# Deferring the RMS row factor in the four dense feed-forward layers of a two-block transformer kernel

## The chip, the cores and the metric

The kernel runs on one core of a Trainium2 chip. The metric is device time in microseconds (us): the median of three runs of the kernel before the change is 1970.35 us (1969.31 to 1970.43).

Engine names are those of the profile: PE multiplies matrices, PEld loads its weights, DVE is the vector engine, ACT the scalar engine, POOL the general-purpose one, SP issues most transfers.

## The reference, cut to what matters

There are 256 tokens of width 1024. A first block of two layers (mixer and mixture of experts) is followed by a second block, which has the dense layers that this case is about. Cut to its core, it computes:

```python
def rms_norm(x, g):
    x32 = x.astype(jnp.float32)
    y = x32 * lax.rsqrt(jnp.mean(x32 * x32, axis=-1, keepdims=True) + NORM_EPS)
    return (y * g.astype(jnp.float32)).astype(x.dtype)

def swiglu(h, w_gate, w_up, w_down):
    return (jax.nn.silu(h @ w_gate) * (h @ w_up)) @ w_down

for layer in range(2):
    x = x + 0.5 * swiglu(rms_norm(x, ffn_pre_norm[layer]), ...)     # dense layer, D_FF = 2816
    h = rms_norm(x, mix_norm[layer])
    x = x + (attention mixer if layer == 0 else convolution mixer)(h)
    x = x + 0.5 * swiglu(rms_norm(x, ffn_post_norm[layer]), ...)    # dense layer
return rms_norm(x, final_norm)
```

The factor rsqrt(mean(x*x)) is one number for each token (a row of x). It commutes with a matrix product over the width: (r*x) @ W = r * (x @ W).

## The kernel before, in words

All weights stream from memory in units of 1 MB (128 x 2048 numbers), through a ring of three slots. SP loads a unit into `RAW`; ACT copies it, rounded, into `HI` (L811); DVE writes the rest `RAW - HI` into `LO` (L1234). Activations are split in the same way (`XTH`/`XTL`, `CTH`/`CTL`, `HH`/`HL`), and PE makes every product three times (L340 to L342: high by high, high by low, low by high). The order on each engine is written out by hand and the engines wait for each other by semaphores; an engine executes its own queue in order. A slot's `HI` and `LO` may be overwritten when PE has used the unit (`w_used`), its `RAW` may be loaded again when `LO` is written (`w_split`).

A dense layer (`swiglu` on PE, `ffn` on every engine) has 11 chunks of 256 hidden columns. Each chunk takes three units: gate (48 products of 256 columns into PSUM bank 0), up (48 more, bank 1) and down (24 products of 512 columns into the accumulator `Y`). PE runs gate(0), up(0), gate(1), up(1), down(0), gate(2), up(2), down(1) and so on. ACT computes `SG = silu(bank 0)` (L903); DVE computes `HT = SG * bank 1` (L1374); ACT and DVE split `HT` into `HH` and `HL` (L917, L1243), on which down waits. Behind each unit that PE has used, ACT and DVE split one unit further on (`split`).

Between layers stands a hand-over. DVE adds the result to the residual stream, one tile of 128 tokens after the other (`residual`, L1323). ACT takes the sum of squares of each tile (`squares`, L872) and the square root (L873). DVE inverts it and multiplies the rows (`rms`, L1330) into `XN`. PE transposes `XN` (L402) into the four PSUM banks, after eight products of which nothing is used (`keep_awake`, L412; 32 of them ahead of the first dense layer). ACT scales with the norm's weight into `XTH` (L849), DVE makes `XTL` (L1272), and PE can start on gate(0), bank by bank. When a hand-over begins, one weight unit is split already (gate(0)); `split(2)` behind the `scaled` call on ACT and DVE splits the two units up(0) and gate(1).

The four dense layers start after a layer norm at 963 us of the span (the first), after the attention mixer at 1283 us (the second), directly after the second at 1477 us (the third), and after the convolution mixer at 1774 us (the fourth). In the first, DVE also computes the angles of the rotary embedding behind its `split(2)` (L1670 to L1688).

Of the kernel before, what the change touches and what calls it, by code (L numbers as in the profile page):

```python
# [23 lines left out]
P = 128  # L24
# [30 lines left out]
def build_kernel(nc, a, out):  # L55

    with ExitStack() as ctx:
# [65 lines left out]
        rt_full r_dve r_act gt_ready gt_sb  # L123
        h_mul h_gb h_hi h_lo
        cq_act cq_done rope_cs rope_act q_ev qt_full sgw_tp vn_ready sgo_ready mix_full
        conv_done""".split()
# [178 lines left out]

        TMP = [ar(512 * j, 512) for j in range(4)]

        CSB = [ar(2048 + 512 * z, 2, S) for z in range(2)]
# [5 lines left out]
        def _(pe):  # L314
# [8 lines left out]
            def read(b):  # L323

                pe.wait_ge(p_free[b], n.uses[b])
# [88 lines left out]
            def renewed(products=8):  # L414
# [3 lines left out]
                transposes(XN, "xn_ready", (k - 1, k))  # L418

            def fresh(k):  # L420

                if k % 2 == 0:
                    pe.wait_ge(p_free[k // 2], xt_uses[k // 2])
# [31 lines left out]

            def ffn(chunks, peel):
                def gate_up(i=0, uses=None, first=False):
                    if uses is None:
                        claim(0)
                    else:  # L460
                        pe.wait_ge(p_free[0], uses + i)
                    cols_T(0, i, new=first)
                    if first:
                        read(1)
                    else:
                        pe.wait_ge(s["h_mul"], n.next("hm") + i)
                    cols_T(1, i)

                def down(i, start, stop):
                    pe.wait_ge(s["h_lo"], n.next("h") + i)  # L470
# [7 lines left out]
                yclaim(1)  # L478
                down(0, True, False)
# [7 lines left out]
                n.uses[0] += loops  # L487
# [3 lines left out]
                n.next("hm")  # L491
                down(0, False, True)

# [26 lines left out]
            def swiglu(peel=0):  # L520
                for _ in ffn(D_FF // UC, peel):
                    pass
# [144 lines left out]

            renewed(32)
            swiglu()
            renewed()  # L670
            for j in range(7):
# [99 lines left out]
            out_rows()  # L771
            renewed()
            swiglu()
            renewed()
            swiglu()
            renewed()
            for j in range(12):
# [4 lines left out]
            out_rows()  # L782
            renewed()
            swiglu(peel=1)
# [4 lines left out]
        def _(act):  # L789
# [86 lines left out]
            def rms(g, then=SILU_SET):  # L876
# [22 lines left out]
            def ffn(chunks, peel, gated):  # L899
                def gate(i=0):  # L900
                    used(i)

                    act.activation(SG[:, :], PB[:, 0, :], ACT.Silu).then_inc(p_free[0], 1)  # L903
                    split(1, i)
# [17 lines left out]

                gate()
                up()
# [13 lines left out]
                if gated:  # L938
                    n.n["hg"] += loops - 1
                for j in range(1 + loops, chunks - 1):  # L940
                    gate()
                    up()
                    hidden(last=j == chunks - 2)
# [150 lines left out]

            rms(70)
            ffn(D_FF // UC, 0, False)
# [91 lines left out]
            mixer_out()  # L1188
            rms(70 + 32)
            ffn(D_FF // UC, 0, False)  # L1190
            rms(70 + 8)
            ffn(D_FF // UC, 0, False)
# [14 lines left out]
            mixer_out()  # L1207
            rms(70 + 40)
            ffn(D_FF // UC, 1, False)
# [5 lines left out]
        def _(dve):  # L1215
# [103 lines left out]
            def residual(scale):  # L1319

                for t in range(NT):
                    tile_done(t)
                    dve.scalar_tensor_tensor(out=X[:, t, :], in0=Y[:, t, :], scalar=scale, in1=X[:, t, :],  # L1323
                                             op0=ALU.mult, op1=ALU.add).then_inc(s["x_sum"], 1)
# [41 lines left out]
            def ffn(chunks, peel, layer=None):  # L1366

                gated = layer is not None

                def mul(i=0):  # L1370

                    if n.at("hh"):
# [18 lines left out]
                def gate(i=0):  # L1391
                    used(i)
                    split(1, i)

                def hidden(i=0, down=True, last=False):
# [8 lines left out]
                    elif down:  # L1404
                        split(1, i)

                gate()
                used()
# [20 lines left out]
                n.n["hh"] += loops - 1  # L1429
                n.n["hm"] += loops - 1  # L1430
                for j in range(1 + loops, chunks - 1):
                    gate()
                    up(0, j + 1)
                    hidden(last=j == chunks - 2)
# [230 lines left out]

            rms(70)

# [21 lines left out]
            ffn(D_FF // UC, 0)  # L1689
            residual(0.5)  # L1690
            rms(70 + 16)
# [111 lines left out]
            residual(1.0)  # L1803
            rms(70 + 32)
            ffn(D_FF // UC, 0)
            residual(0.5)
            rms(70 + 8)
            ffn(D_FF // UC, 0)
            residual(0.5)
            rms(70 + 24)  # L1810
# [29 lines left out]
            residual(1.0)  # L1840
            rms(70 + 40)
            ffn(D_FF // UC, 1)
            residual(0.5)
            dve.wait_ge(s["fin_in"], 16)
# [145 lines left out]
```

## Time and profile before

| what | value |
|---|---|
| median of three timed runs | 1970.35 us |
| the profiled execution (its span; the page gives no other time for it) | 1975.8 us |
| PE busy | 1865.2 us, 94% of the span |
| DVE busy | 1069.1 us, 54% |
| ACT busy | 851.7 us, 43% |
| mean transfer rate | 162 GB/s |

The profiled execution is 5.45 us (0.3%) longer than the median of the timed runs. An engine that is busy 94% of the span sets the time almost everywhere; what the others do matters where PE stands still, which is between layers. The granted PE clock is given as a share of full speed: 1.00 is 2.4 GHz, 0.50 is 1.2 GHz.

### The profile page before, as it was taken

The numbers are of one execution on the slowest core, as the hardware profiler recorded it, in microseconds if no ns is written. First come the engines' busy times: TensorE is split into PE (matmuls) and PEld (weight loads), VectorE is DVE, ScalarE is ACT, GpSimd is POOL, SyncE is SP. The second block draws the span as 40 slices with busy tenths as digits, with TensorE's granted clock in tenths as the row PEclk, the third lists the DMA queues.
The fourth block names the chain that finished last, engine by engine and source line by source line (L and its number), as shares of the span: only waits on it lengthen the run. The fifth ranks groups of instructions, "written<-read, shape, count | busy, mean of one in ns | idle before, by whom it ended". The sixth has DMA issues, their size and how long they took to land.

```text
span 1975.8 us, 31053 instructions
## 1 busy us (share of the span) xinstructions
PE 1865.2 (94%) x12912; PEld 1735.0 (88%) x12912; DVE 1069.1 (54%) x1024; ACT 851.7 (43%) x885; POOL 107.3 (5%) x119
## 2 busy tenths in 40 slices
PE   5998899999897899999999998999999999999998
PEld 5996789999796799999899988789989998989997
DVE  3675745555655745555744455454445445655544
ACT  3635333344455334433444356454344344434443
POOL 4151200000200200000000000000000000000000
PEclk8989999999898899999999999999999999999999
DMA  7431465555441365555565544155555554545552
GB/s 239 150 107 64 129 203 182 189 190 180 147 143 43 107 214 191 187 178 187 155 192 182 180 148 155 54 169 179 184 170 176 185 191 150 192 149 172 190 186 91
DMA packets 241250, 320.12 MB, mean 162 GB/s; under 512 B 10015, under 2 KB 215130, under 8 KB 240922
## 3 DMA queue, kind: packets, MB, share of 16 engines
q1 hardware_dynamic: 239114, 309.35, 48.7%
q0 software_dynamic: 2064, 9.73, 1.5%
q8 instruction: 54, 0.88, 0.2%
q14 instruction: 18, 0.15, 0.0%
HBM read 317.98 MB, written 1.08 MB: 161 GB/s over the span
## 4 chain that ended last, share of the span: by engine, by line
PE 86%; DVE 6%; DMA 3%; ACT 3%; issue 2%; POOL 1%; SPq 0%; DVEq 0%; ACTq 0%; POOLq 0%
PE PB L340 19%; PE PB L341 18%; PE PB L342 18%; PE Y L340 9%; PE Y L341 8%; PE Y L342 8%; DMA RAW<-in_a_w_in 1%; DVE XTL L1243 1%; PE Y L549 1%; ACT HI L811 1%; DMA AR<-gate_scratch 1%; DVE ST L1297 1%; POOL AR L1922 1%; DVE XN L1294 0%; DMA RAW<-in_even_w_out 0%
## 5 line engine op out<-in xcount | busy, mean ns | idle before, releaser
L1234 DVE TENSOR_TENSOR LO<-RAW,HI 128x2048 fp32r<-128x2048 f32 (+1 forms) x297 | 670.2, 2259 | 548.8 <-ACT HI L811 548.7
L340 PE MATMUL PB<-XTH,HI 128*128 128x256 f32 x2896 | 827.9, 286 | 13.0 <-DVE XTL L1272 6.7
L341 PE MATMUL PB<-XTL,HI 128*128 128x256 f32 x2896 | 824.1, 285 | 0.0
L342 PE MATMUL PB<-XTH,LO 128*128 128x256 f32 x2896 | 823.8, 284 | 0.0
L811 ACT ACTIVATE HI<-RAW 128x2048 fp32r<-128x2048 f32 (+1 forms) x297 | 556.9, 1879 | 327.7 <-PE PB L342 260.6
L340 PEld LDWEIGHTS PB<-XTH,HI 128*128 128x128 f32 x2896 | 560.6, 194 | 20.2 <-DVE XTL L1272 7.9
L341 PEld LDWEIGHTS PB<-XTL,HI 128*128 128x128 f32 x2896 | 560.8, 194 | 2.5
L342 PEld LDWEIGHTS PB<-XTH,LO 128*128 128x128 f32 x2896 | 560.4, 193 | 0.0
L340 PE MATMUL Y<-HI,HH 128*128 128x512 f32 x560 | 220.9, 394 | 6.3 <-DVE HL L1243 6.3
L341 PE MATMUL Y<-LO,HH 128*128 128x512 f32 x560 | 220.4, 394 | 0.0
L342 PE MATMUL Y<-HI,HL 128*128 128x512 f32 x560 | 219.3, 392 | 0.0
L917 ACT ACTIVATE HH<-HT 128x512 fp32r<-128x512 f32 x70 | 44.2, 631 | 244.1 <-PE Y L342 234.5
L903 ACT ACTIVATE SG<-PB 128x512 f32<-128x512 f32 x76 | 45.4, 597 | 237.6 <-PE PB L342 237.6
L340 PEld LDWEIGHTS Y<-HI,HH 128*128 128x128 f32 x560 | 106.3, 190 | 27.7 <-issue 7.3
L342 PEld LDWEIGHTS Y<-HI,HL 128*128 128x128 f32 x560 | 106.1, 190 | 22.9
L341 PEld LDWEIGHTS Y<-LO,HH 128*128 128x128 f32 x560 | 106.4, 190 | 19.6
L1243 DVE TENSOR_TENSOR HL<-HT,HH 128x512 fp32r<-128x512 f32 x70 | 48.4, 692 | 132.8 <-ACT HH L917 132.8
L1374 DVE TENSOR_TENSOR HT<-SG,PB 128x512 f32<-128x512 f32 x76 | 52.3, 688 | 77.7 <-PE PB L342 77.5
L340 PE MATMUL Y<-HI,CTH 128*128 128x512 f32 x176 | 70.4, 400 | 9.1 <-DVE CTL L1243 9.1
L341 PE MATMUL Y<-LO,CTH 128*128 128x512 f32 x176 | 69.6, 395 | 0.0
L342 PE MATMUL Y<-HI,CTL 128*128 128x512 f32 x176 | 69.5, 395 | 0.0
L340 PE MATMUL PB<-HI,XTH 128*128 128x256 f32 (+1 forms) x208 | 60.5, 291 | 1.5 <-DVE XTL L1272 1.5
(303 smaller groups left out, 1510.8 us busy)
## 6 DMA issues: line engine op xcount, KB each, us to landing
RAW<-in_w_gate SPq DMA_DIRECT2D x32, 1024.0 KB, 5.4
RAW<-in_w_up SPq DMA_DIRECT2D x32, 1024.0 KB, 5.5
RAW<-in_w_down SPq DMA_DIRECT2D x32, 1024.0 KB, 5.0
RAW<-in_ffn_pre_w_gate SPq DMA_DIRECT2D x22, 1024.0 KB, 5.3
RAW<-in_ffn_pre_w_up SPq DMA_DIRECT2D x22, 1024.0 KB, 5.3
RAW<-in_ffn_pre_w_down SPq DMA_DIRECT2D x22, 1024.0 KB, 4.9
RAW<-in_ffn_post_w_gate SPq DMA_DIRECT2D x22, 1024.0 KB, 5.3
RAW<-in_ffn_post_w_up SPq DMA_DIRECT2D x22, 1024.0 KB, 5.3
```

The lines of the kernel that those rows point to most:

```text
L340: pe.matmul(out_ap, ah, bh, start=start, stop=False)
L341: pe.matmul(out_ap, ah, bl, start=False, stop=False)
L342: return pe.matmul(out_ap, al, bh, start=False, stop=stop)
L549: mm = pe.matmul(Y[:, m % 2, o:o + rhs.free_size()], lhs, rhs, start=True, stop=True)
L811: act.activation(HI[:, slot, 0:w], RAW[:, slot, 0:w], ACT.Copy).then_inc(s["w_hi"], 1)
L903: act.activation(SG[:, :], PB[:, 0, :], ACT.Silu).then_inc(p_free[0], 1)
L917: act.activation(CTH[:, 0:2, :] if last else HH[:, :, :], HT[:, :], ACT.Copy).then_inc(s["h_hi"], 1)
L1234: dve.tensor_tensor(LO[:, slot, 0:w], RAW[:, slot, 0:w], HI[:, slot, 0:w].bitcast(F32), ALU.subtract).then_inc(s["w_split"], 1)
L1243: return dve.tensor_tensor(lo, src, hi.bitcast(F32), ALU.subtract)
L1297: did(dve.bn_stats(ST[:, t, 6 * h:6 * h + 6], XN[:, t, h * 512:(h + 1) * 512]))
L1374: dve.tensor_tensor(HT[:, :], SG[:, :], PB[:, 1, :], ALU.mult).then_inc(s["h_mul"], 1)
L1922: pool.tensor_tensor(low, low, halves(KK, B)[0], ALU.mult).then_inc(s["m_low"], 1)
```

## The change

For the four dense layers (not for the mixers' norms, nor the final one), PE transposes the residual stream `X` as soon as it is summed, without the row factor. The factor is computed later: `squares` stands behind `scaled` on ACT. DVE writes it on a diagonal (`RDG`), PE multiplies this by a matrix of ones behind gate(0) (`row_factors`), which lays the 256 factors along the free axis in every partition, and ACT copies them to `RBC`. Each gate product is multiplied by `RBC` on DVE (`by_rows`) ahead of silu, which ACT now computes in place in `SG`. The up product isn't multiplied; instead the residual sum uses 0.5 times the factor, one for each row, in place of the constant 0.5. The `keep_awake` ahead of the first dense layer has 8 products in place of 32.

```diff
+            def renewed_raw():
+                keep_awake(8)
+                k = n.next("xs", NT)
+                transposes(X, "x_sum", (k - 1, k))
+
+            def row_factors():
+                pe.wait_ge(s["r_diag"], n.next("rdg"))
+                for t in range(NT):
+                    mm = pe.matmul(Y[:, 0, t * P:(t + 1) * P], ONES[:, :], RDG[:, t, :], start=True, stop=True)
+                mm.then_inc(s["r_full"], 1)
...
                     cols_T(0, i, new=first)
                     if first:
+                        if deferred:
+                            row_factors()
                         read(1)
...
-            renewed(32)
+            renewed_raw()
             swiglu()
...
@@ ACT
+            def rms_deferred(g):
+                scaled(g, None, XTH)
+                squares()
+                table(SILU_SET)
+                split(2)
...
+                    if gated:
+                        act.activation(SG[:, :], PB[:, 0, :], ACT.Silu).then_inc(p_free[0], 1)
+                    else:
+                        if first:
+                            act.wait_ge(s["r_full"], n.next("rf"))
+                            act.activation(RBC, Y[:, 0, 0:S], ACT.Copy).then_inc(s["r_row"], 1)
+                        act.wait_ge(s["g_row"], n.next("gr") + i)
+                        act.activation(SG[:, :], SG[:, :], ACT.Silu).then_inc(s["silu"], 1)
                     split(1, i)
...
@@ DVE
+            def rms_deferred(g):
+                scaled(g, None, XTH, XTL)
+                for t in range(NT):
+                    inverse(t)
+                    did(dve.tensor_scalar(ST[:, t, 11:12], ST[:, t, 15:16], 0.5, None, ALU.mult))
+                    dve.tensor_scalar(RDG[:, t, :], IDENT[:, :], ST[:, t, 15:16], None, ALU.mult)\
+                        .then_inc(s["r_diag" if t == NT - 1 else "rdg_first"], 1)
+                split(2)
...
+                def by_rows(i=0):
+                    g = SG[:, :].rearrange("p (j t) -> p j t", j=2)
+                    if n.at("hm"):
+                        dve.wait_ge(s["h_mul"], n.at("hm") + i)
+                    dve.tensor_tensor(g, PB[:, 0, :].rearrange("p (j t) -> p j t", j=2), bc(RBC.unsqueeze(1), 2, S), ALU.mult)\
+                        .then_inc(s["g_row"], 1)
...
                 def gate(i=0):
                     used(i)
+                    if not gated:
+                        by_rows(i)
                     split(1, i)
...
-            residual(0.5)
+            residual(None)
```

On ACT, at the hand-over ahead of the second dense layer (the others read alike), the kernel before has this order; L872 is the sum of squares, L855 a table load, `XTH` the scaled transposes, `HI` a half of a weight unit.

```order
L811 ACTIVATE HI<-RAW 128x2048 [waits w_used,raw_in2]
L855 ACT_TABLE_LOAD [waits w_used]
L872 ACTIVATE XN,ST<-X 128x1024 [waits x_sum]
L873 ACTIVATE ST<-ST,COLS 128x1 [waits act_chain]
...
L855 ACT_TABLE_LOAD
L849 ACTIVATE XTH<-PB,COLS,PV 128x256 [waits tp_full]
L849 ACTIVATE XTH<-PB,COLS,PV 128x256
...
L811 ACTIVATE HI<-RAW 128x2048 [waits w_used,raw_in0]
L811 ACTIVATE HI<-RAW 128x2048 [waits w_used,raw_in1]
L903 ACTIVATE SG<-PB 128x512 [waits w_used]
```

On ACT at the same place, the changed kernel has this order; L902 is the sum of squares, L944 the copy to `RBC`.

```order
L841 ACTIVATE HI<-RAW 128x2048 [waits w_used,raw_in2]
L885 ACT_TABLE_LOAD [waits w_used]
L879 ACTIVATE XTH<-PB,COLS,PV 128x256 [waits tp_full]
L879 ACTIVATE XTH<-PB,COLS,PV 128x256
...
L902 ACTIVATE XN,ST<-X 128x1024 [waits x_sum]
L903 ACTIVATE ST<-ST,COLS 128x1 [waits act_chain]
...
L885 ACT_TABLE_LOAD
L841 ACTIVATE HI<-RAW 128x2048 [waits w_used,raw_in0]
L841 ACTIVATE HI<-RAW 128x2048 [waits w_used,raw_in1]
L944 ACTIVATE AR<-Y 128x256 [waits r_full,w_used]
L946 ACTIVATE SG<-SG 128x512 [waits g_row]
```

The two sums of squares and the table load have moved from in front of `XTH` to between `XTH` and the two `HI` copies of up(0) and gate(1).

On DVE, behind those two units' `LO`, the kernel before goes on in this order; `LO` is the other half of a weight unit, `HT` the hidden product, `HL` its low half.

```order
L1234 TENSOR_TENSOR LO<-RAW,HI 128x2048 [waits w_hi] x2
L1234 TENSOR_TENSOR LO<-RAW,HI 128x2048 [waits w_hi,w_used]
L1374 TENSOR_TENSOR HT<-SG,PB 128x512 [waits h_lo,w_used]
L1234 TENSOR_TENSOR LO<-RAW,HI 128x2048 [waits w_hi,h_mul]
L1234 TENSOR_TENSOR LO<-RAW,HI 128x2048 [waits w_hi,w_used]
L1243 TENSOR_TENSOR HL<-HT,HH 128x512 [waits h_hi]
```

On DVE at the same place, the changed kernel has this order; L1431 is `by_rows`, the first of them for gate(0), the second for gate(1).

```order
L1279 TENSOR_TENSOR LO<-RAW,HI 128x2048 [waits w_hi] x2
L1431 TENSOR_TENSOR SG<-PB,AR 128x512 [waits h_mul,w_used,r_row]
L1279 TENSOR_TENSOR LO<-RAW,HI 128x2048 [waits w_hi]
L1440 TENSOR_TENSOR HT<-SG,PB 128x512 [waits h_lo,silu,w_used]
L1279 TENSOR_TENSOR LO<-RAW,HI 128x2048 [waits w_hi,h_mul]
L1431 TENSOR_TENSOR SG<-PB,AR 128x512 [waits h_mul,w_used]
L1279 TENSOR_TENSOR LO<-RAW,HI 128x2048 [waits w_hi]
L1288 TENSOR_TENSOR HL<-HT,HH 128x512 [waits h_hi]
```

One more instruction stands in front of the `LO` that follows each gate, and the second of them also stands ahead of the first `HL`.

## Rows read from the trace of the kernel before

**Rows 1.** The page, parts 1 and 4: busy time; the chain's shares.
```profile
PE 1865.2 (94%) x12912; PEld 1735.0 (88%) x12912; DVE 1069.1 (54%) x1024; ACT 851.7 (43%) x885; POOL 107.3 (5%) x119
...
PE 86%; DVE 6%; DMA 3%; ACT 3%; issue 2%; POOL 1%; SPq 0%; DVEq 0%; ACTq 0%; POOLq 0%
```

**Rows 2.** Chain of waits, second hand-over (start us, us, what).
```profile
1282.85 1.24 DVE X L1323
1284.11 1.16 ACT XN L872 x2
1285.29 0.30 ACT ST L873
...
1285.82 0.77 DVE XN L1330
1286.62 0.45 PE PB L402 x2
1287.10 1.03 ACT XTH L849 x2
...
1289.17 0.36 PE PB L340
```

**Rows 3.** Timeline of PE, second hand-over (start us, us, engine line op).
```profile
1282.65 1.97 PE L412 MATMUL PB<-XTH,CTH 128*128 128x512 f32 x8
...
1295.39 0.28 PE L342 MATMUL PB<-XTH,LO 128*128 128x256 f32 x1
1295.51 0.28 PE L340 MATMUL PB<-XTH,HI 128*128 128x256 f32 x1
```

**Rows 4.** Timeline of ACT, same hand-over.
```profile
1285.60 1.28 ACT L855 ACT_TABLE_LOAD   x1
...
1290.70 3.75 ACT L811 ACTIVATE HI<-RAW 128x2048 fp32r<-128x2048 f32 x2
```

**Rows 5.** Timeline of DVE, same hand-over.
```profile
1292.69 4.50 DVE L1234 TENSOR_TENSOR LO<-RAW,HI 128x2048 fp32r<-128x2048 f32 x2 [0.92 <-ACT HI L811]
```

**Rows 6.** Timeline of ACT, a table load in the attention mixer.
```profile
1214.46 1.28 ACT L855 ACT_TABLE_LOAD   x1
1215.76 0.38 ACT L1149 ACTIVATE AR<-PB 128x256 f32<-128x256 f32 x1
```

**Rows 7.** Timeline of PE, behind a stop in the convolution mixer.
```profile
1750.79 0.77 PE L340 MATMUL Y<-HI,CTH 128*128 128x512 f32 x1 [3.51 <-DVE CTL L1243]
```

**Rows 8.** Busy time by stretch: us, PE, PEld, DVE, ACT, POOL; PE clock; DMA.
```profile
1750.50:1754.00 3.50, 3.21 (x8) 2.56 (x9) 2.33 (x2) 1.11 (x1) 0.00 (x0) 0.51 0.02 7
...
965.50:972.30 6.80, 5.09 (x22) 4.72 (x23) 4.32 (x9) 5.88 (x10) 0.30 (x1) 0.50 0.65 179
```

**Rows 9.** Timeline of PE, gate(0) of the first dense layer.
```profile
969.74 0.41 PE L342 MATMUL PB<-XTH,LO 128*128 128x256 f32 x1
969.96 0.41 PE L340 MATMUL PB<-XTH,HI 128*128 128x256 f32 x1
```

**Rows 10.** Timeline of DVE, first dense layer, last step before down(0).
```profile
992.89 0.68 DVE L1243 TENSOR_TENSOR HL<-HT,HH 128x512 fp32r<-128x512 f32 x1
```

**Rows 11.** Timeline of PE, first product of that down(0).
```profile
993.83 0.47 PE L340 MATMUL Y<-HI,HH 128*128 128x512 f32 x1
```

**Rows 12.** Timeline of DVE, first hand-over and the rotary angles.
```profile
962.09 1.28 DVE L1308 SCALAR_TENSOR_TENSOR X<-XN,ST,LNB 128x1024 f32<-128x1024 f32 x1
...
965.12 1.20 DVE L1330 TENSOR_SCALAR XN<-X,ST 128x1024 f32<-128x1024 f32 x1
...
977.10 0.16 DVE L1670 CAST SM<-POS 128x2 f32<-128x2 int32 x1
...
979.68 2.29 DVE L1234 TENSOR_TENSOR LO<-RAW,HI 128x2048 fp32r<-128x2048 f32 x1
```

**Rows 13.** Timeline of ACT, first hand-over.
```profile
967.10 3.75 ACT L849 ACTIVATE XTH<-PB,COLS,PV 128x256 fp32r<-128x256 f32 x8 [0.92 <-PE PB L402]
...
976.60 0.60 ACT L903 ACTIVATE SG<-PB 128x512 f32<-128x512 f32 x1 [2.14 <-PE PB L342]
```

More of the change, by code:

```diff
@@ L124, in build_kernel @@
         h_mul h_gb h_hi h_lo
+        r_diag rdg_first r_full r_row g_row silu
         cq_act cq_done rope_cs rope_act q_ev qt_full sgw_tp vn_ready sgo_ready mix_full
@@ L306, in build_kernel @@
         TMP = [ar(512 * j, 512) for j in range(4)]
+        RBC, RDG = ar(0, S), ar(S, NT, P)
         CSB = [ar(2048 + 512 * z, 2, S) for z in range(2)]
@@ L454, in mem_outputs, with ffn @@
                 mm.then_inc(s["ao_full"], 1)
-            def ffn(chunks, peel):
+            def ffn(chunks, peel, deferred=False):
                 def gate_up(i=0, uses=None, first=False):
-                    if uses is None:
+                    if first:
+                        claim(0, counted=not deferred)
+                    elif deferred:
+                        pe.wait_ge(s["g_row"], n.next("gr") + i)
+                    elif uses is None:
                         claim(0)
@@ L478, in ffn @@
                 yclaim(1)
+                if deferred:
+                    pe.wait_ge(s["r_row"], n.next("rrow"))
                 down(0, True, False)
@@ L486, in ffn @@
                 n.n["hm"] += loops - 1
-                n.uses[0] += loops
+                if deferred:
+                    n.n["gr"] += loops - 1
+                else:
+                    n.uses[0] += loops
                 for j in range(1 + loops, chunks - 1):
@@ L491, in ffn @@
                 n.next("hm")
+                if deferred:
+                    n.next("gr")
                 down(0, False, True)
@@ L520, in swiglu @@
             def swiglu(peel=0):
-                for _ in ffn(D_FF // UC, peel):
+                for _ in ffn(D_FF // UC, peel, True):
                     pass
@@ L666, in _ @@
             moe(1)
-            renewed(32)
+            renewed_raw()
             swiglu()
+            n.next("xs", NT)
             renewed()
@@ L771, in _ @@
             out_rows()
-            renewed()
+            renewed_raw()
             swiglu()
-            renewed()
+            renewed_raw()
             swiglu()
+            n.next("xs", NT)
             renewed()
@@ L782, in _ @@
             out_rows()
-            renewed()
+            renewed_raw()
             swiglu(peel=1)
@@ L899, in ffn, with gate @@
             def ffn(chunks, peel, gated):
-                def gate(i=0):
+                def gate(i=0, first=False):
                     used(i)
-                    act.activation(SG[:, :], PB[:, 0, :], ACT.Silu).then_inc(p_free[0], 1)
+                    if gated:
+                        act.activation(SG[:, :], PB[:, 0, :], ACT.Silu).then_inc(p_free[0], 1)
+                    else:
+                        if first:
+                            act.wait_ge(s["r_full"], n.next("rf"))
+                            act.activation(RBC, Y[:, 0, 0:S], ACT.Copy).then_inc(s["r_row"], 1)
+                        act.wait_ge(s["g_row"], n.next("gr") + i)
+                        act.activation(SG[:, :], SG[:, :], ACT.Silu).then_inc(s["silu"], 1)
                     split(1, i)
@@ L921, in hidden @@
                         split(1, i)
-                gate()
+                gate(first=True)
                 up()
@@ L939, in ffn @@
                     n.n["hg"] += loops - 1
+                else:
+                    n.n["gr"] += loops - 1
                 for j in range(1 + loops, chunks - 1):
@@ L1188, in _ @@
             mixer_out()
-            rms(70 + 32)
+            rms_deferred(70 + 32)
             ffn(D_FF // UC, 0, False)
-            rms(70 + 8)
+            rms_deferred(70 + 8)
             ffn(D_FF // UC, 0, False)
@@ L1207, in _ @@
             mixer_out()
-            rms(70 + 40)
+            rms_deferred(70 + 40)
             ffn(D_FF // UC, 1, False)
@@ L1322, in residual @@
                     tile_done(t)
-                    dve.scalar_tensor_tensor(out=X[:, t, :], in0=Y[:, t, :], scalar=scale, in1=X[:, t, :],
+                    by = ST[:, t, 11:12] if scale is None else scale
+                    dve.scalar_tensor_tensor(out=X[:, t, :], in0=Y[:, t, :], scalar=by, in1=X[:, t, :],
                                              op0=ALU.mult, op1=ALU.add).then_inc(s["x_sum"], 1)
@@ L1368, in ffn @@
                 gated = layer is not None
+                def by_rows(i=0):
[4 more added lines that the diff above has]
+                        .then_inc(s["g_row"], 1)
                 def mul(i=0):
+                    if not gated:
+                        dve.wait_ge(s["silu"], n.next("si") + i)
                     if n.at("hh"):
@@ L1392, in gate @@
                     used(i)
+                    if not gated:
+                        by_rows(i)
                     split(1, i)
@@ L1405, in hidden @@
                         split(1, i)
+                if not gated:
+                    dve.wait_ge(s["r_row"], n.next("rrow"))
                 gate()
@@ L1430, in ffn @@
                 n.n["hm"] += loops - 1
+                if not gated:
+                    n.n["si"] += loops - 1
                 for j in range(1 + loops, chunks - 1):
@@ L1664, in _ @@
             layer_norm(None, None)
-            rms(70)
+            rms_deferred(70)
             dve.wait_ge(s["pos_in"], 16)
@@ L1803, in _ @@
             residual(1.0)
-            rms(70 + 32)
+            rms_deferred(70 + 32)
             ffn(D_FF // UC, 0)
-            residual(0.5)
-            rms(70 + 8)
+            residual(None)
+            rms_deferred(70 + 8)
             ffn(D_FF // UC, 0)
-            residual(0.5)
+            residual(None)
             rms(70 + 24)
@@ L1840, in _ @@
             residual(1.0)
-            rms(70 + 40)
+            rms_deferred(70 + 40)
             ffn(D_FF // UC, 1)
-            residual(0.5)
+            residual(None)
             dve.wait_ge(s["fin_in"], 16)
```

2 lines of the change are left out of this document (1 added, 1 removed).

## The prediction

> **What bounds the kernel now.** I read the page first. PE is busy for 94% of the span and has 86% of the chain that ends last [rows 1]; DVE and ACT have half their time free. So an instruction added to DVE or ACT in the middle of a dense layer costs nothing unless PE waits for it there, and the change is worth what it does at the four hand-overs. Next I read the chain through one of them, the second [rows 2]. From the last down product to the first gate product (1282.83 to 1289.17, 6.3 us) the path runs through residual 1.24, square 1.16, root 0.30, reciprocal, row multiply 0.77, transposes 0.45, `XTH` 1.03, then `XTL` up to PE's start. The change takes the square, the root and the row multiply out of it. Last I read the timelines of the three engines, for what is second there and for who waits behind the moved squares.
>
> **What the removal gives.** `X` of the second tile is complete at 1284.09, so the transposes could begin 2.5 us before 1286.62. But PE is still at the eight unused products: they run from 1282.65 to 1284.62 and are issued 0.226 us apart (1.97 less the last one's 0.39, over 7) [rows 3], so the first tile's eight transposes can't start before 1284.46. They take some 0.9 us (four pairs at half of the 0.45 that a pair takes with its tail [rows 2]), the second tile's first pair is done 0.4 us behind, at 1285.74, where it is 1287.0 now. So `XTH` starts at 1285.83 in place of 1287.10: 1.27 us gained, half of the 2.5, and gate(0) starts at 1287.90. gate(0) is paced by `XTH` and `XTL`, as now. It hands over to up(0) at 1295.51 now [rows 3], and would at 1294.24.
>
> **What the move costs: up(0)'s weights.** At a hand-over only gate(0)'s weights are split. ACT makes the `HI` of up(0) right behind `XTH`, from 1290.70 [rows 4], and DVE's `LO` follows from 1292.69, 4.50 for two [rows 5], so the first is done at 1294.96, only 0.5 us before PE takes it at 1295.51. That is all the slack there is. In the changed order both squares, both roots and a table load stand between. One square with its root is 1.48 us (1284.11 to 1285.59) [rows 2], and the load is 1.28 [rows 4]: 2 x 1.49 + 1.30 = 4.28 us with the gaps. ACT's times become: `XTH` from 1285.83, squares from 1289.43 (3.60 later, as `HI` follows now), table load 1292.45, `HI` 1293.75, first `LO` 1295.74 to 1298.00. PE can start up(0) at 1298.13 (0.13 from a DVE end to a PE start, as from `XTL` to 1289.17): 2.62 us later than now. `row_factors` are two products of 128 columns; the nearest row is two transposes in 0.45, and even at twice that they lie in this stop, since DVE has the diagonal by 1293.2. The copy to `RBC` (at most a 256-column `XTH`, 0.47) stands behind both `HI`s and holds up nobody on PE.
>
> At the ScalarE page of the Trainium skill (ScalarE: Activation LUTs, "What ACT_TABLE_LOAD costs") a switch of table sets has a drain of some 1.38 us beside the 1.28 of the load. This trace shows the load alone: it takes 1.28, and the next instruction starts 0.02 behind its end [rows 6]. By the page each hand-over would lose 1.38 more, 5.5 in all; I go by the row, and keep the page's version as a rival.
>
> **The clock.** In the changed kernel PE stands still from about 1294.8 to 1298.1, 3.3 us. In the trace the stop of 3.51 us before 1750.79 [rows 7] is followed by 3.4 us at 0.51 of full speed, the 1.2 GHz level [rows 8]. The stop of the present hand-over is in pieces of at most 1.5 us and the clock stays up. At the low level gate products start 0.22 apart (969.74, 969.96) [rows 9], at the high one 0.12 (1295.39, 1295.51) [rows 3]. So 3.4 us of low clock complete 16 products, which take 1.9 at full speed: 1.5 to 1.6 us lost. Bounds: 0 if the clock doesn't fall, and 3.1 if the low stretch is as long as the 6.8 us that the trace has before 972.3 [rows 8]. I take 1.6, the row with the most similar stop.
>
> **The second wait: down(0).** The first chunk's `HL` is made behind gate(1)'s `LO`. It ends at 993.57 [rows 10], and down(0) starts at 993.83 [rows 11], on it: no slack. `by_rows` (a 128x512 operation on DVE, 0.69 by the same-sized `HL`) now stands ahead of silu, hence ahead of `HI`, `LO` and `HL`. down(0) comes 0.65 us later. In later chunks `HL` is made behind the previous down, some 11 us ahead of its use, so there `by_rows`, the wait of silu for it, and of the hidden product for silu, are hidden under PE's products; if that cover were gone it would be 0.7 x 10 x 4 = 28 us, but nothing in the order takes it away. The residual sum with a scalar from memory is 0.0 to 0.06 longer (1.28 for L1308, 1.24 for L1323) [rows 2, 12]; I take 0.
>
> **Second, third and fourth layer:** 2.62 + 1.6 + 0.65 = 4.85 us each, 14.6 in all. The hand-overs of the third and the fourth read like that of the second, so one stands for three.
>
> **First layer.** No unused products are in the way here: eight are long over. `X` is complete at 963.37 in place of `XN` at 966.32 [rows 12], so everything moves 2.95 forward, `XTH` from 967.10 to 964.15 [rows 13]. By the same chain (3.60 + 4.28 + 1.99 + 2.27 + 0.13) up(0) can start at 976.4. Today silu starts at 976.60 [rows 13], so up(0) starts at 976.4: the gain and the cost cancel. The low clock in gate(0) (965.5 to 972.3, already there [rows 8]) is hidden under this wait, also if it gets longer with 24 fewer unused products. Then DVE: second `LO` to 978.6, rotary angles 2.58 (977.10 to 979.68) [rows 12] to 981.1, `by_rows` 981.8, silu 982.5, `HI` 984.3, `LO` of up(1) 986.7, hidden product 987.4, `LO` of down(0) 989.6, and only now the second `by_rows`, 990.3, although gate(1) was done at 988.0 (976.4 and two units of 48 products at 0.12). silu, `HI`, `LO` and `HL` follow (0.6, 1.9, 2.3, 0.7), down(0) starts at 996.0 in place of 993.83: 2.2 us lost. If PE lost 1.6 to the clock before, that is contained in it. So 2.2.
>
> **Sum:** 14.6 + 2.2 = 16.8 us slower. Against the profiled execution 1975.8 + 16.8 = 1992.6; the median of the runs is 5.45 below that span, so 1970.35 + 16.8 = **1987.1 us**.
>
> **Rivals.**
>
> *The clock holds.* The same waits, without 3 x 1.6: 12.0 slower, 1982.3. For it: the stop is 0.2 us shorter than the one before 1750.79. Against: no row shows a stop this long with full speed behind it. 17%.
>
> *The low clock lasts longer*, as before 972.3: 3 x 1.5 more, 1991.6. For it: that stretch had small stops in it; here PE has a whole unit of work without a stop, as behind 1750.79. 15%.
>
> *The drain of the page*: ACT is held 1.38 us longer by the load; four times, 1987.1 + 5.5 = 1992.6. Rows 6 speak against it. 4%.
>
> *Faster: up(0) doesn't wait.* If its `LO` were ready when gate(0) ends, the gain of the shorter path stays: 3 x 1.27 + 2.95 = 6.8, less the later down(0), 4 x 0.65: 4.2 faster, 1966.2. It decides from the point at which `LO` is 3.9 us earlier than I have it (1298.13 against 1294.24), that is if the squares didn't stand in front of `HI`. The order on ACT says that they do. 3%, with 1% for a change that does less than it says.
>
> **How the numbers follow.** My forecast has 60%. The range takes in the two clock rivals and the drain: 1980 to 1993. Faster by over 0.2% (3.9 us, about what a measurement of this kernel tells from no change) 3%, within 0.2% 2%, slower 95%.
>
> **What would show it.** In the second, third and fourth hand-over: `XTH` starts about 3.0 us behind the last down product instead of 4.3; two squares and the load between `XTH` and `HI`; PE waiting some 3.3 us for DVE's `LO` ahead of up(0), then a clock of 0.5 for some 3.4 us; a shorter wait for `HL` ahead of down(0), longest in the first layer. In the steady chunks, no wait. It is wrong if PE waits for `by_rows` in the loop, if up(0) doesn't wait, or if the time moves by less than 8 us.

## The result and the profile after

| | before | after |
|---|---|---|
| median of the runs, us | 1970.39 (1969.31 to 1970.57, 4 runs) | 1984.40 (1983.25 to 1986.09, 4 runs) |
| ratio, 95% interval | | 1.0065 (1.0047 to 1.0084) |
| span of the profiled execution, us | 1975.8 | 1984.4 |
| mean granted clock | 0.972 | 0.974 |

The changed kernel is 14.0 us slower; the forecast was 16.8 us slower (1987.1), with a range from 1980 to 1993. The page of the changed kernel, parts 1 and 4, against [rows 1]:

```profile
PE 1863.4 (94%) x12904; PEld 1735.9 (87%) x12904; DVE 1096.3 (55%) x1076; ACT 854.0 (43%) x889; POOL 107.4 (5%) x119
...
PE 83%; DVE 7%; ACT 4%; DMA 3%; issue 2%; POOL 0%; SPq 0%; ACTq 0%; DVEq 0%
```

PE has nearly the same work and DVE 27 us more, which nobody waits for as such. What moved is in the chain: three points less of PE, one more each of DVE and ACT.

The two profiled spans differ by 8.6 us only, and this has to be cleared up before any line is read. The shown execution of the kernel before was a long one: a run's recorded time is 1.7 us above its span (1986.09 and 1984.4 for the changed kernel's, the longest of its four), so 1975.8 stands for about 1977.5, an estimate, and lies above all four timed runs before. I cut both traces where the residual sum of the second tile starts, the one that completes `X` (ahead of the first dense layer: where LayerNorm's second write of `X` ends), and so get one time for each dense layer and each mixer:

```
us                ahead of   dense 1  attention  dense 2  dense 3  convolution  dense 4   four dense
                  dense 1                                                                 layers
before            963.37     194.48   125.00     194.15   194.11   103.26       194.12    776.86
after             957.98     197.90   121.72     197.33   199.98   103.44       198.64    793.85
before, again     960.98     193.39   121.18     195.10   195.15   103.36       194.12    777.76
after, again      960.32     196.29   124.93     199.77   198.83   103.27       197.34    792.23
```

The last two lines are second profiled executions of both kernels (`e8_before_again`, `e7_after_again`). The stretches that the change doesn't touch vary from one execution to the next: 958 to 963 us ahead of the first dense layer, and 121.2 or 125.0 in attention, with either kernel. The dense layers alone show the change: +17.0 us in the first pair, +14.5 in the second.

**Where it went.** The second hand-over, chain of waits of the changed kernel (start us, us, what), against [rows 2]:

```profile
1277.56 1.82 PE PB L414 x8
1279.38 1.10 PE PB L404 x10
1280.51 3.76 ACT XTH L879 x8
1284.27 1.04 ACT XN L902 x2
1285.34 0.29 ACT ST L903
1285.63 1.05 ACT XN L902 x2
1286.82 0.20 issue
1287.02 1.28 ACT L885
1288.31 1.92 ACT HI L841
1290.26 2.30 DVE LO L1279
1292.56 0.14 issue
1292.70 0.36 PE PB L342
```

The square, the root and the row multiply of [rows 2] are gone from the path to gate(0): the transposes start behind the eight unused products, and `XTH` starts 2.9 us behind the start of the second residual sum (1277.60 to 1280.51), where it was 4.25. But the chain no longer goes through gate(0) and its products at all. It goes from `XTH` along ACT: two squares with their roots, the table load, then `HI`, and on DVE `LO` of up(0). PE waits for that, in all four layers. PE's timeline has it in brackets, first the starts of up(0) in layers 1 to 4, then of down(0) in layers 1 and 2:

```profile
970.94 0.36 PE L342 MATMUL PB<-XTH,HI 128*128 128x256 f32 x1 [0.97 <-DVE LO L1279]
1292.70 0.36 PE L342 MATMUL PB<-XTH,HI 128*128 128x256 f32 x1 [3.15 <-DVE LO L1279]
1490.03 0.55 PE L342 MATMUL PB<-XTH,HI 128*128 128x256 f32 x1 [3.15 <-DVE LO L1279]
1793.46 0.55 PE L342 MATMUL PB<-XTH,HI 128*128 128x256 f32 x1 [3.16 <-DVE LO L1279]
...
990.25 0.47 PE L342 MATMUL Y<-HI,HH 128*128 128x512 f32 x1 [1.80 <-DVE HL L1288]
1310.92 0.47 PE L342 MATMUL Y<-HI,HH 128*128 128x512 f32 x1 [0.71 <-DVE HL L1288]
```

And stretches at these stops (length in us; busy us and instructions of PE; PE's granted clock; DMA share and GB/s):

```profile
990.50:994.50 4.00, 4.00 (x12) 0.57 0.91 271
1289.50:1292.70 3.20, 0.05 (x2) 1.00 0.00 0
1292.70:1296.00 3.30, 3.30 (x27) 1.00 0.64 191
...
1490.00:1496.50 6.50, 6.47 (x32) 0.54 0.82 289
1793.40:1796.50 3.10, 3.04 (x15) 0.52 0.62 192
```

The same 3.15 us stop had three outcomes. In layer 2 the clock stayed at 2.4 GHz, and the layer took 197.33: +3.2. In layers 3 and 4 it fell to 1.2 GHz within the stop (the first product already takes 0.55 instead of 0.36), and stayed there for most of the 6.5 us shown behind it in layer 3 (6.0 us, reckoned from the mean clock of 0.54), +5.9, and for 3.0 us of the 3.1 in layer 4, +4.5.

### The profile page after: what moved, and what is told of

Read it like the earlier page. It is cut to its first block, busy times and chain, and to the rows that moved or that the text cites. A ratio compares the mean times of both kernels' runs of the same rounds, so it can differ in the third digit from the quotient of the medians.

```text
span 1984.4 us, 31196 instructions
## 1 busy us (share of the span) xinstructions
PE 1863.4 (94%) x12904; PEld 1735.9 (87%) x12904; DVE 1096.3 (55%) x1076; ACT 854.0 (43%) x889; POOL 107.4 (5%) x119
## 4 chain that ended last, share of the span: by engine, by line
PE 83%; DVE 7%; ACT 4%; DMA 3%; issue 2%; POOL 0%; SPq 0%; ACTq 0%; DVEq 0%
PE PB L342 18%; PE PB L343 18%; PE PB L344 18%; PE Y L342 9%; PE Y L343 8%; PE Y L344 8%; ACT HI L841 2%; DVE LO L1279 1%; DMA RAW<-in_a_w_in 1%; DVE XTL L1288 1%; PE Y L577 1%; ACT XTH L879 1%; ACT XN L902 1%; PE PB L404 1%; DMA AR<-gate_scratch 1%
## 5 line engine op out<-in xcount | busy, mean ns | idle before, releaser
L946 ACT ACTIVATE SG<-SG 128x512 f32<-128x512 f32 x44 | 27.8, 632 | 178.9 <-DVE SG L1431 178.9
L940 ACT ACTIVATE SG<-PB 128x512 f32<-128x512 f32 x32 | 19.1, 597 | 100.3 <-PE PB L344 100.3
```

Of the source, the lines that this page charges most:

```text
L946: act.activation(SG[:, :], SG[:, :], ACT.Silu).then_inc(s["silu"], 1)
```

## The experiments

One profiled execution each, and for the first four and the last two also timed runs beside the kernel before (12 for `e4_all` and `e10_all_keep8`, 6 for the other four, 17 of the kernel before). The times of all dense layers, cut as above:

```
us                 dense 1  dense 2  dense 3  dense 4  four    median of the runs  before beside it  ratio, 95% interval
e1_split_first     195.91   195.44   195.43   197.00   783.78  1978.32             1969.45           1.0050 (1.0031 to 1.0070)
e2_hidden_first    194.26   197.71   197.85   198.91   788.73  1982.21             1969.45           1.0066 (1.0047 to 1.0085)
e3_fill            197.90   197.34   197.36   197.34   789.94  1979.79             1969.45           1.0052 (1.0035 to 1.0068)
e4_all             191.87   192.11   192.11   192.08   768.17  1963.70             1969.45           0.9970 (0.9959 to 0.9982)
e5_rotary_early    195.22   197.31   200.03   198.70   791.26  1984.17 (one run)   1968.00 (one run)
e6_before_keep8    193.61   195.11   195.12   194.11   777.95  1968.78 (one run)   1968.00 (one run)
e10_all_keep8      191.86   192.98   193.02   192.99   770.85  1963.79             1969.76           0.9971 (0.9958 to 0.9983)
e9_all_keep2       191.88   191.83   191.93   191.83   767.47  1961.64             1969.76           0.9957 (0.9942 to 0.9973)
```

**The weights of up(0) ahead of the squares.** My theory was that the squares in front of `HI` make the stop. So `HI` and `LO` of up(0) go ahead, and the row factors' products into the middle of up(0):

```
         scaled(g, None, XTH)
+        split()
         squares()
         table(SILU_SET)
-        split(2)
+        split()
```

> The changed kernel, with the weight halves of up(0) made right behind XTH and XTL, ahead of the squares and the table load, and with the row factors' two products in the middle of up(0) instead of in front of it. Theory (the moved squares and load are what PE waits for): the stop of 3.15 us ahead of up(0) is gone in layers two to four, and with it the low clock behind it; these hand-overs become 0.6 us shorter than in the kernel before (1.27 gained on the path, 0.65 lost at down(0)); the first layer stays about as in the changed kernel, since the rotary angles still stand ahead of by_rows. In all 1 to 2 us slower than the kernel before, 1971 to 1973. Rival (the loss lies in the added work of the chunks, not in this order): still about 1984.

The stop ahead of up(0) is gone, and layers 2 and 3 take 195.4 instead of the 197.3 that the changed kernel needs with a steady clock. That the stop came from the order on ACT is shown: the moved products alone can't have removed it, since in the changed kernel the diagonal was written by 1287.58 (DVE L1387, 0.28 from 1287.30), and PE waited for `LO` until 1292.56. But the hand-over is not faster than before, as I had expected it to be: the median is 1978.32 (1972.38 to 1984.18), where I had 1971 to 1973, and the profiled execution is the fastest of the six. The second unit of weights now has the late place. Timeline of DVE, and below it of PE, in the second hand-over of this kernel:

```profile
1288.65 0.68 DVE L1433 TENSOR_TENSOR SG<-PB,AR 128x512 f32<-128x512 f32 x1
1291.83 2.29 DVE L1280 TENSOR_TENSOR LO<-RAW,HI 128x2048 fp32r<-128x2048 f32 x1 [2.50 <-ACT HI L841]
...
1296.96 0.68 DVE L1433 TENSOR_TENSOR SG<-PB,AR 128x512 f32<-128x512 f32 x1
1300.23 2.29 DVE L1280 TENSOR_TENSOR LO<-RAW,HI 128x2048 fp32r<-128x2048 f32 x1 [2.58 <-ACT HI L841]
1302.44 0.68 DVE L1289 TENSOR_TENSOR HL<-HT,HH 128x512 fp32r<-128x512 f32 x1
```

```profile
1303.38 0.47 PE L342 MATMUL Y<-HI,HH 128*128 128x512 f32 x1 [2.19 <-DVE HL L1289]
```

The first `by_rows` and silu come late, `LO` and the hidden product follow, the second `by_rows` (1296.96) stands behind them all, and silu, `HI`, `LO` and `HL` behind that. PE stands still for 2.2 us ahead of down(0) instead, in all four layers. In the fourth a low clock follows (0.57 from 1797.5 to 1801.5), and that layer took 197.00; in the others the clock held.

**The hidden product ahead of the second gate.** This takes the second `by_rows` and silu out from between the hidden product and its `HL`, in the dense layers:

```
-    gate()
     hidden(down=False)
+    gate()
```

> The changed kernel, with the first chunk's HH and HL made ahead of the second gate step (silu, by_rows and the weight split behind gate(1)) on ACT and DVE. Theory (by_rows delays the first HL): PE no longer waits for HL ahead of down(0); that wait was 0.71 us in layers two to four and 1.80 in the first, so 3.9 us less than the changed kernel, 1980.5. Rival (down(0) would then wait for something else, such as its weight halves): no change, 1984.4.

The wait for `HL` ahead of down(0) is gone from all four layers. In the first layer that brought 3.6 us (197.90 to 194.26): the 1.80 of the stop and the low clock behind it. In layers 2 to 4 it should have brought 0.7, to 196.6; each of them was 1.1 to 2.3 us above that, with a low clock behind the 3.15 us stop at up(0) in each (0.50 to 0.53 in the 2.5 us from 1288.5, the 3.5 from 1486.0 and the 6.0 from 1787.5). So the 0.7 is not shown there by itself, and the median of 1982.21 stays above the 1980.5 expected.

**No stop, same wait.** Thirteen unused products behind the row factors' products keep PE at work while it waits for `LO`, in layers 2 to 4. Nothing is earlier for it, so only the clock can change:

```
     row_factors()
+    for _ in range(fill):
+        pe.matmul(PB[:, 2, :], CTH[:, 0, 0:P], XTH[:, 0:2, :], start=True, stop=True)
```

> The changed kernel, with 13 products of which nothing is used in the stop ahead of up(0) in layers two to four (2.9 of its 3.15 us). No wait is taken away. Theory (a low clock follows the stop in some of the three hand-overs, 1.6 us each on average): no stretch of low clock in up(0), and up to 4.8 us less than the changed kernel, 1979.6 to 1982. Rival (the clock does not count, or the products delay up(0)): 1984.4 or more.

Stretches of this kernel: the same three hand-overs, and down(0) of the first layer, which had no such products (us; busy us and instructions of PE, PEld, DVE, ACT and POOL; PE's clock; DMA share, GB/s):

```profile
1292.00:1296.00 4.00, 3.82 (x23) 3.10 (x22) 3.91 (x2) 2.13 (x3) 0.00 (x0) 1.00 0.20 27
1489.00:1496.50 7.50, 7.30 (x51) 6.53 (x50) 5.09 (x3) 4.41 (x5) 0.00 (x0) 1.00 0.44 159
1792.50:1796.50 4.00, 3.84 (x32) 3.87 (x33) 2.82 (x3) 1.15 (x2) 0.00 (x0) 1.00 0.67 228
992.50:996.50 4.00, 4.00 (x12) 3.14 (x11) 2.50 (x2) 0.00 (x0) 0.00 (x0) 0.57 0.91 275
```

All three layers take 197.34 to 197.36, which is what the changed kernel has where its clock holds (197.33, and 197.34 in the second execution). This splits the loss of a layer in two: 3.22 us for the waits (197.34 less 194.12), and what the clock adds. The median, 1979.79, is within the 1979.6 to 1982 expected.

**The rotary angles early.** For the first layer I had said that the angles on DVE push the second `by_rows` behind the other work. Here they run ahead of the row factors, while DVE waits anyway:

```
 def rms_deferred(g, between=None):
     scaled(g, None, XTH, XTL)
+    if between is not None:
+        between()
```

> The changed kernel, with the rotary angles (2.6 us on DVE) between XTL and the reciprocals of the first hand-over, where DVE waits for the squares. Theory (in the first layer the angles push by_rows of gate(1) back, PE stops 1.80 us ahead of down(0), and a low clock follows): the stop shrinks to the 0.71 us of the other layers and no low clock follows; the first dense layer, from the complete X to its last down product, takes 195 to 195.5 us in place of 197.90. Rival (the stop there comes from the hand-over itself): 197.9. The other layers as in the changed kernel.

The first layer took 195.22, 2.7 less than 197.90, and the other three the same as in the changed kernel. The stop ahead of down(0) is down from 1.80 to 0.7 us, so the angles are its cause. That is 1.1 of the 2.7; the rest is the low clock behind the stop, which the changed kernel didn't have in every execution either (196.29 in the second).

**Fewer unused products before.** The change also cut the unused products of the first hand-over from 32 to 8. The kernel before with this alone:

```
-            renewed(32)
+            renewed(8)
```

> The kernel before, with 8 unused products in place of 32 ahead of the first dense layer. Theory (the clock is low in gate(0) there in any case, and gate(0) is what PE runs next): the low stretch begins earlier, 0 to 2 us more in the first layer (194.48 before), no other layer changes. Rival (the 32 products were what held the time down): over 3 us more.

193.61, as against 194.48 and 193.39 of the kernel before. As far as one execution shows, fewer of them cost nothing, so this part of the change is clear. Layers 2 and 3 show something else: 195.1 with a low clock behind the hand-over. The kernel before's second execution has it too (195.10, 195.15). So the clock falls in some executions of the kernel before as well, at a cost of 1.0 us each. I had expected no other layer to change.

**Both kernels once more**, unchanged, to see what an execution varies by itself.

> The changed kernel once more, for a second profile. Theory: whether the clock falls in the 3.15 us stop differs from execution to execution; layers two to four take 197.34 us each where it doesn't and 198.4 to 200 where it does; the first takes 197.9 again; the attention mixer and all that comes ahead of 960 us vary by some us without a cause in the change. Rival (the difference between the layers is of the layers): 197.3, 200.0 and 198.6 again.

> The kernel before once more, for a second profile. Theory: the four dense layers take 194.48, 194.15, 194.11 and 194.12 us again to 0.1; the stretch ahead of the first hand-over, 963.37 us in the first profile, and the attention mixer, 125.00, come out up to 5 and 3 us shorter, as they did in every other profile. Rival (the change made those stretches shorter): 963.4 and 125.0 again.

The table of the first section has their times. In the changed kernel the clock went otherwise this time: down within the stop in layer 2, just behind it in layer 3, and in layer 4 not at all. Timeline of PE at up(0) in layers 2 and 3, and the stretches behind (columns as at the stops above):

```profile
1296.63 0.55 PE L342 MATMUL PB<-XTH,HI 128*128 128x256 f32 x1 [3.15 <-DVE LO L1279]
...
1496.40 0.35 PE L342 MATMUL PB<-XTH,HI 128*128 128x256 f32 x1 [3.15 <-DVE LO L1279]
```

```profile
1296.50:1302.50 6.00, 5.87 (x28) 0.52 0.85 275
1496.40:1500.50 4.10, 4.10 (x22) 0.58 0.70 243
```

The stops are equal to the hundredth of a microsecond, but the low clock behind them lasts about 5.8 us in the one and 3.4 in the other (length times twice what the mean clock lacks to 1.00: 6.00 at 0.52, 4.10 at 0.58). Over both executions a layer is 2.64, 2.43, 1.49 and 1.30 us above 197.34 where the low clock so reckoned lasts 6.0, 5.8, 3.4 and 3.0, and 0 to 0.01 below where the clock holds. The stop's length doesn't settle it. Nor is it new each time: `e5_rotary_early`, with the same three stops, came out like the first execution (197.31, 200.03 and 198.70).

Two expectations failed here. The first layer took 196.29 and not 197.9 again, and the kernel before had 193.39, 195.10 and 195.15 where I had expected 194.48, 194.15 and 194.11 to 0.1.

**All repairs together.** The three edits above, with 4 unused products instead of 8 in hand-overs 2 to 4 and 28 in the first. If the reasons are right, the shorter path to gate(0) must then show as a gain.

```
-    def renewed_raw():
-        keep_awake(8)
+    def renewed_raw(products=4):
+        keep_awake(products)
```

> The orders of the two runs before together, with the rotary angles between XTL and the reciprocals, 4 unused products in place of 8 ahead of the transposes of layers two to four (28 in the first). Theory: each of the three hand-overs gains 1.27 + 0.9, the first up to 2.95, and no wait of the changed kernel is left: 8 to 9 us faster than the kernel before, about 1962. Rival (another engine's work is late next, such as the LO of gate(1) or of up(1), which are now made behind the squares): half of it or less, 1966 to 1970.

It is faster than both kernels: 0.9970 of before. A layer takes 192.1 where before takes 194.1 (2.03 us less, reckoned at 2.17) and the first 191.87, 2.6 less (reckoned at 2.95). But the 194.48 of before has a low clock in gate(0); against the 193.39 of its second execution it is 1.5. The four dense layers take 8.7 us less than in the first profile of before, as expected; by the medians the kernel is only 5.8 us faster (3.5 to 8.1 by the interval), and what makes the difference isn't known. No low clock shows in any hand-over. One stop is left, though none was expected: in the first layer the angles now stand in front of `LO` of up(0). `HI` of it is done at 962.36, but DVE is at the angles from 961.38 to 963.94. Timelines of DVE and PE there:

```profile
963.97 2.29 DVE L1284 TENSOR_TENSOR LO<-RAW,HI 128x2048 fp32r<-128x2048 f32 x1
...
966.40 0.36 PE L342 MATMUL PB<-XTH,HI 128*128 128x256 f32 x1 [1.05 <-DVE LO L1284]
```

The chain of its second hand-over (start us, us, what):

```profile
1270.84 0.68 PE PB L416 x3
1271.53 1.11 PE PB L406 x10
1272.63 0.03 issue
1272.66 0.56 ACT XTH L879
```

**How many unused products stand on the path.** In this chain, as in the changed kernel's, PE itself sets the start of `XTH`, 1.29 us behind the first transpose, though `X` has been ready since 1271.88. So I varied only the number, to 8 and to 2.

> The kernel with all three repairs (split(1) ahead of the squares, the hidden product ahead of silu, rotary angles early), but with 8 unused products in the second, third and fourth hand-over in place of 4 (28 in the first, as there). In that kernel XTH starts 1.29 us behind the first transpose, and so it does in the changed kernel (1280.51 behind 1279.22): PE's own issue of transposes paces it, not X. My theory: unused products stand on the path, four more cost 4 x 0.226 = 0.91 us per hand-over: each of the layers 2 to 4 goes from 192.1 to 193.0, the sum by 2.7 us, the first layer stays at 191.9. Rival: X paces the transposes and the products are hidden: all layers stay at 192.1. Other rival: with PE's longer run the clock changes nothing either way; a low clock in the hand-over (+1 or more in one layer) would speak for fewer or more products as its cause.

> The same kernel with 2 unused products in hand-overs 2 to 4. The transposes of tile 1 can start 0.45 us earlier; eight take some 0.9, and X of tile 2 is complete 1.43 us behind the last down product's start (1270.45 to 1271.88), so the second tile's first pair is then held by X for about 0.1: XTH starts 0.37 earlier, layers 2 to 4 come to 191.7 each, 1.1 us less in all. Rival: X already paces: 192.1. Other rival: with less work ahead of the two pauses (before XTH and before the first gate product) the clock falls in gate(0) or up(0), and a layer is 1 to 2.6 us longer than 192.1, as hand-overs in both kernels show in some executions.

Chain with 8, and then with 2, second hand-over:

```profile
1269.84 1.82 PE PB L416 x8
1271.66 1.11 PE PB L406 x10
1272.79 1.03 ACT XTH L879 x2
```

```profile
1270.38 0.46 PE PB L416 x2
1270.84 1.31 PE PB L406 x10
1272.18 1.03 ACT XTH L879 x2
```

With 8 a layer is 0.9 us longer than with 4 (reckoned at 0.91), 2.7 in all: the products are not hidden. With 2 it is only 0.2 to 0.3 shorter (0.4 expected), since the ten transposes now take 1.31 instead of 1.11. `X` of the second tile (complete at 1271.64) probably holds them; no row shows that wait by itself. The clock held with 2 as well. By timed runs the two can't be told from `e4_all`: the medians are 1963.79, 1963.70 and 1961.64, and the intervals of the ratios overlap. The dense layers can, within one execution each.

## Why the prediction was right, point by point

**The path to gate(0)** came out as worked out: `XTH` came at 2.9 us (3.0 forecast), set by the eight unused products. `e10_all_keep8` against `e4_all` shows that they were indeed what held back the rest of the gain.

**up(0)'s weights** also. The stop is 3.15 us (3.3 forecast), and all of it is ACT's chain. `e1_split_first` takes the squares out from in front and the stop is gone. The estimate of 4.28 for squares, roots and load is 4.19 in the trace (1284.12 to 1288.31). The load takes 1.28 (1287.02), and `HI` starts 0.01 behind its end. So the rival of a further 1.38 us per load, which follows the section "What ACT_TABLE_LOAD costs" of the Trainium skill's page ScalarE: Activation LUTs, is refuted here; its 1.28 for the load itself agrees.

**down(0) and `by_rows`** as well, together with the point above: a layer with a steady clock loses 3.22 us (`e3_fill`), and the forecast was 2.62 + 0.65 = 3.27. Counted from the start of the second residual sum, up(0) starts 2.44 us later than before (15.10 against 12.66) and down(0) 3.23 later (33.32 against 30.09).

**The clock, 1.6 us per layer:** the step holds, its size doesn't. Over the six layers 2 to 4 of two executions of the changed kernel, what a layer is above 197.34 is 0, 2.64, 1.30, 2.43, 1.49 and 0: 1.31 in the mean. And I had taken the clock of the kernel before as steady in its hand-overs. The shown execution is (194.11 to 194.15), but over the nine layers of three executions, `e6_before_keep8` included, the mean excess is 0.45. So the change adds 1.31 less 0.45, 0.86 us per layer, where the term was 1.6: 2.2 us too much in three layers. The price itself was right: 3.4 us of low clock were reckoned at 1.5 to 1.6, and cost 1.49 in layer 3 of the second execution. What I had wrong is that every stop is followed by it, and that none was there before. The rival with a steady clock and the one with a longer low stretch each describe some layers of the same execution. Treating them as cases for all three layers at once was wrong.

**The first layer, 2.2 us, is the term that was mis-sized:** it is 3.42 in the shown pair. The mechanism is right, as `e5_rotary_early` shows. up(0) starts 12.96 us behind the complete `X` (957.98 to 970.94; I had 13.0), and the second `by_rows` stands behind everything else on DVE (timeline of the changed kernel), against [rows 10]:

```profile
975.51 0.69 DVE L1431 TENSOR_TENSOR SG<-PB,AR 128x512 f32<-128x512 f32 x1
...
983.83 0.68 DVE L1431 TENSOR_TENSOR SG<-PB,AR 128x512 f32<-128x512 f32 x1
...
989.31 0.69 DVE L1288 TENSOR_TENSOR HL<-HT,HH 128x512 fp32r<-128x512 f32 x1
```

down(0) starts 32.27 behind `X` (32.6 forecast), 1.8 later than the 30.46 before. The failed sentence is "If PE lost 1.6 to the clock before, that is contained in it". I looked only at a low clock ahead of the wait, which the wait does hide. The stop itself brought a new one behind it (0.57 from 990.5), which nothing hides: 3.42 less 1.81 is 1.6. In the second execution this one stayed away, and the layer took 196.29, that is 194.48 and the 1.81. There is a further correction. The kernel before's shown execution had a low clock in gate(0) [rows 8]; without it this layer takes 193.39 (second execution). So the loss of a changed layer with a steady clock is 2.9 against a steady kernel before. Over two executions of the changed kernel and three of the old one (with `e6_before_keep8`) the layer is 3.3 longer: 197.1 against 193.8. (`e3_fill`, whose first layer is the changed kernel's, took 197.90 too; with it the difference is 3.5.)

**The sum:** 3 x (3.22 + 0.86) + 3.3 = 15.5 us by the mean of the profiled executions, 14.0 by the medians (the interval of the ratio allows 9.3 to 16.6). The forecast of 16.8 lies just above that. It has one error of 2.2 up and one of 1.1 down, plus 3 x 0.05. That they offset each other in part is luck. The 1.5 us between 15.5 and 14.0 are not explained. Untouched stretches vary by up to 5 us from one execution to the next, which is enough for such a difference; that it comes from there isn't shown.

**Two side conditions** held. PE doesn't wait for `by_rows` in the steady loop, and the whole list of PE's waits for these two makers is now

```profile
PE PB L342 <- DVE LO L1279: 17.3, 6, 6.3
...
PE Y L342 <- DVE HL L1288: 7.9, 6, 2.0
```

(us in total, times, longest), where the kernel before has 7.4 in 2 waits and 6.3 in 2: the new ones are the four stops at up(0) and four at down(0). And faster only if up(0) doesn't wait: `e4_all` is that rival come true. Its size isn't that rival's 4.2 us, since it also has the early hidden product, the early angles and fewer unused products. With eight of these, as in the kernel before, layers 2 to 4 are 1.13 us shorter than there (`e10_all_keep8`, 192.98 to 193.02), near the 1.27 that the path was to gain. What the other repairs would give without the change was not run; but the kernel before has no wait for `HL` in a dense layer that they could remove. By that the change itself was worth having, and the order of the work around it made it slower.

## What to carry to other kernels

When work is taken off the path to an engine's next step, follow each moved instruction to its new place and read who stands behind it there: here two squares and a table load moved in front of the next unit's weights, and cost more than the path had gained. Repair one such stop and look for the next in line before you judge the change; of four edits no single one beat the kernel before, and three of them together, with fewer unused products, did. Even there one repair stands in another's way: the angles are early for `by_rows`, and in front of up(0)'s `LO`. And compare the stretches that a change touches over several executions rather than spans, since untouched stretches moved by a third of the effect and more.

## What the runs showed of the hardware

The granted clock after a stop isn't a matter of the stop's length alone. In these runs PE's clock fell behind a stop of 1.80 us (990.25, first layer) and held behind the same stop of 1.79 in the second execution. It held in one of three stops of 3.15 us and fell in the two others, and so again in the second execution and in `e5_rotary_early`; in `e2_hidden_first` it fell in all three. Behind the four stops of 2.2 us of `e1_split_first` it fell once. What a fall costs follows the time at 1.2 GHz behind the stop: 1.3 us for 3.0, and 2.6 for 6.0 (changed kernel, layers 4 and 3). That is 0.44 us for each, and the spacing of gate products gives much the same: 0.12 us at the high level and 0.22 at the low one leave 0.45 of the time lost.

The clock didn't fall in the three hand-overs in which unused products filled the stop, nor in any of the twelve of the three kernels with all repairs. Of these the nine of layers 2 to 4 have no stop at up(0) or down(0), though each has a pause of 1.46 us ahead of gate(0), and the three of the first layer have the remaining one of 1.05 at up(0). Yet the kernel before, with the same pause of 1.46 us and two of 0.46 and 0.48 ahead of it, had a fall there in four of nine; in one (`e8_before_again`, layer 3) the first product behind the pause already takes 0.55. All four came in executions on one chip, and the experiments without a fall ran on another, so the chip isn't ruled out as a reason. Which earlier work decides it, these runs don't tell.
